# First tiles and weight chunks in halves, thirteen low parts on GpSimd, and a new static order in a hybrid attention block

**Trace summary.** One profiled execution on the slowest core, in us unless ns is written; L12 is line 12 of the kernel. 1 busy time (PEld: TensorE's weight loads), 2 busy tenths in 40 slices (PEclk: granted clock), 3 DMA queues, 4 the chain that ended last, 5 costly groups with the idle time before them and its releaser, 6 DMA issues.

```text
span 318.7 us, 4881 instructions; the slowest of 8 cores (316.6 to 318.7 us)
## 1 busy us (share of the span) xinstructions
PE 304.0 (95%) x1825; PEld 267.6 (84%) x1825; DVE 234.1 (73%) x443; ACT 208.1 (65%) x353; POOL 11.8 (4%) x28
## 2 busy tenths in 40 slices
PE   8689999999999999999999999999999999998992
PEld 6689988889988888888999999889999888777681
DVE  3679944658978867989687858667654557898993
ACT  3689838554554655866864666798745568898833
POOL 1020500000000010000000100000001000000000
PEclk9799999999999999999999999999999999999997
DMA  7859794200301241233513471603460905989911
GB/s 180 292 148 285 181 254 137 68 0 0 121 20 61 70 130 47 74 125 100 156 56 87 120 194 26 193 0 84 124 186 11 229 31 135 298 259 302 287 39 66
DMA packets 16232, 41.24 MB, mean 129 GB/s; under 512 B 1601, under 2 KB 7777, under 8 KB 16082
## 3 DMA queue, kind: packets, MB, share of 16 engines
q1 hardware_dynamic: 14976, 37.23, 40.1%
q0 software_dynamic: 1232, 3.72, 4.6%
q10 hardware_dynamic: 2, 0.00, 0.0%
HBM read 40.42 MB, written 0.52 MB: 128 GB/s over the span
## 4 chain that ended last, share of the span: by engine, by line
PE 75%; DVE 13%; ACT 7%; DMA 2%; issue 2%; SPq 0%; ACTq 0%; DVEq 0%
PE ps L562 19%; PE ps L564 18%; PE ps L563 18%; PE ps L741 5%; PE ps L772 5%; DVE wl L1017 3%; PE ps L728 3%; PE ps L729 3%; DMA raw<-in_w_chunks 2%; DVE xl L1017 2%; PE ps L582 2%; DVE pt L1230 2%; ACT ka L868 1%; ACT wh L837 1%; DVE prob L1224 1%
## 5 line engine op out<-in xcount | busy, mean ns | idle before, releaser
L562 PE MATMUL ps<-wh,xh 128*128 128x256 f32 (+1 forms) x224 | 71.2, 318 | 3.8 <-DVE xl L1168 2.7
L563 PE MATMUL ps<-wl,xh 128*128 128x256 f32 (+1 forms) x224 | 70.0, 312 | 0.0
L564 PE MATMUL ps<-wh,xl 128*128 128x256 f32 (+1 forms) x224 | 69.9, 312 | 0.0
L1017 DVE TENSOR_TENSOR wl<-raw,wh 128x1024 fp32r<-128x1024 f32 x48 | 58.2, 1218 | 10.8 <-ACT wh L837 10.6
L837 ACT ACTIVATE wh<-raw 128x1024 fp32r<-128x1024 f32 x48 | 49.9, 1053 | 19.0 <-PE ps L564 11.8
L562 PE MATMUL ps<-xh,wh 128*128 128x512 f32 (+2 forms) x136 | 52.4, 385 | 0.2 <-DVE wl L1017 0.2
L564 PE MATMUL ps<-xh,wl 128*128 128x512 f32 (+2 forms) x136 | 51.4, 378 | 0.0
L563 PE MATMUL ps<-xl,wh 128*128 128x512 f32 (+2 forms) x136 | 51.3, 377 | 0.0
L562 PEld LDWEIGHTS ps<-wh,xh 128*128 128x128 f32 x224 | 43.2, 193 | 6.4 <-DVE xl L1168 2.9
L564 PEld LDWEIGHTS ps<-wh,xl 128*128 128x128 f32 x224 | 43.2, 193 | 2.3
L563 PEld LDWEIGHTS ps<-wl,xh 128*128 128x128 f32 x224 | 43.2, 193 | 2.0
(11 more groups left out here) (213 smaller groups left out, 464.1 us busy)
## 6 DMA issues: line engine op xcount, KB each, us to landing
raw<-in_w_chunks SPq DMA_DIRECT2D x50, 512.0 KB, 4.8
xt<-in_x SPq DMA_DIRECT2D x8, 512.0 KB, 6.6
over_h<-in_w_chunks SPq DMA_DIRECT2D x6, 512.0 KB, 7.2
over_l<-in_w_chunks SPq DMA_DIRECT2D x6, 512.0 KB, 7.6
w<-in_w POOLq DMA_DIRECT2D x1, 1024.0 KB, 10.4
table<-in_tab_slc POOLq DMA_DIRECT2D x1, 512.0 KB, 5.3
table<-in_tab_dil POOLq DMA_DIRECT2D x1, 512.0 KB, 5.8
x_own<-in_x POOLq DMA_DIRECT2D x1, 512.0 KB, 4.7
```

What stands on the lines that cost most here:

```text
L562: nc.tensor.matmul(dst, lh, rh, start=first, stop=False, skip_group_check=True)
L563: nc.tensor.matmul(dst, lh, rl, start=False, stop=False, skip_group_check=True)
L564: return nc.tensor.matmul(dst, ll, rh, start=False, stop=last, skip_group_check=True)
L1017: nc.vector.tensor_tensor(low, given, high.bitcast(f32), ALU.subtract).then_inc(s_wl, 1)
```

**Starting point.**

| what | before |
|---|---|
| median of 3 runs | 322.92 us (322.42 to 323.65) |
| the profiled execution: time, span of its slowest core | 320.53 us, 318.7 us |
| TensorE matmul busy | 304.0 us (95%) |
| TensorE weight load busy | 267.6 us (84%) |
| VectorE busy | 234.1 us (73%) |
| ScalarE busy | 208.1 us (65%) |
| GpSimd busy | 11.8 us (4%) |
| moved from and to memory | 41.24 MB, mean 129 GB/s |

**Task.**

```python
def hybrid_layer(xn, w_in, ..., w_br_nsa, w_br_dil, w_out):
    proj = jnp.einsum('bsd,dc->bsc', xn, w_in)            # queries, keys, values, gates, z, merge gates
    q_n, kv_n, g_n, z_n, qkv_d, z_d, mg = jnp.split(proj, offs, axis=-1)
    o_nsa = nsa_attention(...).reshape(B, S, NSA_WIDTH) * jax.nn.silu(z_n)      # 8 heads
    o_dil = dilated_attention(...).reshape(B, S, DIL_WIDTH) * jax.nn.silu(z_d)  # 8 heads
    mg = jax.nn.sigmoid(mg.reshape(B, S, 2, D_MODEL))
    merged = (mg[:, :, 0] * jnp.einsum('bsc,cd->bsd', o_nsa, w_br_nsa)
              + mg[:, :, 1] * jnp.einsum('bsc,cd->bsd', o_dil, w_br_dil))
    return jnp.einsum('bsd,de->bse', merged, w_out)

def reference(x, norm_g, w_in, ..., w_out, final_g):
    xn = rmsnorm(x, norm_g[0])
    h = x + hybrid_layer(xn, w_in[0], ...)
    return rmsnorm(h, final_g)
```

**Change tried.** The first two tiles of tokens and the first two chunks of weights are loaded and cut in halves of 512 columns (`HALVED`, `FINE`; `HA`, `LA` are the first half of a chunk's high and low part). For those tiles ScalarE squares the first half and VectorE the second, and both halves are normed, transposed and cut with semaphores of their own. Thirteen chunks, all after item 16, have their low part made by GpSimd (`Wp`) instead of VectorE. The order of the loads and the list `ORDER` are new. Two mask tables are loaded from ScalarE's queue instead of GpSimd's, and the last scaling is split at column 384 instead of 512, with ScalarE's part stored from its own queue.

```diff
 ORDER = """
-F F F NM0 F F F F GB Wl SQ0 F Wh F GC XT0 F F NM1 SQ1 F Wl F VN7:0 F Wh XT1 VN7:1 SQ2 NM2 NM3 SQ3 E VN3:0 XT2 E VN3:1 SQ4 NM4
+SQ0 F F F F F F NM0 F HA F LA GB Wh XT0 GC SQ1 Wl F NM1 F VN7:0 Wh LA Wl HA XT1 F NM2 SQ2 E VN7:1 NM3 SQ3 VN3:0 XT2 NM4 SQ4 VN3:1
...
-S16 Wl Z1:0 Wh Wh Wl PV15 Wl Wh E ZT0 X16 N16
+S16 E Z1:0 Wh Wp Wp Wh ZT0 Wl PV15 Wp Wh X16 N16 Z1:1
...
-S22 T21 Wl PV20 BRnsa.0:0 X22 Wh L21 N22 E Wl BRnsa.0:1 PV21 O21 T22 Wh Wh X23
+S22 Wh T21 Wp PV20 BRnsa.0:0 X22 Wh L21 N22 Wl E O21 BRnsa.0:1 PV21 Wh Wh Wp T22 X23
...
-    Wl O23 Wh BRdil.0:1 G3 Wl BRdil.1:1 Wh Wh Wh BRnsa.1:0 MT0 TB Wl E BRnsa.1:1 Wl E Wh MT1 MT2 WO.1:0 ME0 E Wl ME1 Wl MT3 Wl
-    WO.0:0 WO.0:1 Wh Wh Wl WO.1:1 ME2 Wh Wl WO.0:2 ME3 Wl WO.0:3 Wl WO.1:2 WO.1:3 Wh Wh E E
+    O23 BRdil.0:1 Wh BRdil.1:1 G3 Wl Wh BRnsa.1:0 Wh TB Wl MT0 E BRnsa.1:1 Wl E MT1 Wh ME0 E Wp ME1 WO.1:0 MT2 Wh Wh Wl MT3 WO.0:0
+    Wl WO.1:1 ME2 Wh WO.0:1 Wl Wh WO.0:2 Wl ME3 Wl WO.0:3 WO.1:2 Wh Wl Wh WO.1:3 E E
 """
-LOADS = "x0 w0 x1 w1 x2 x3 w2 x4 x5 w3 x6 x7 w4".split()
+LOADS = "x0 w0 w1 x1 x2 x3 w2 x4 w3 x5 x6 w4 x7".split()
...
+                    if c < FINE:
+                        sp.dma_start(raw[c][:, 0:HALF], w_chunks[c][:, 0:HALF]).then_inc(s_raw_first[c], 16)
+                        sp.dma_start(raw[c][:, HALF:D], w_chunks[c][:, HALF:D]).then_inc(s_raw[RAW[c]], 16)
+                        return
...
+                    if n < HALVED:
+                        sp.dma_start(xt[n][:, 0:HALF], x_v[TILE_ORDER[n]][:, 0:HALF]).then_inc(s_x[n], 16)
+                        sp.dma_start(xt[n][:, HALF:D], x_v[TILE_ORDER[n]][:, HALF:D]).then_inc(s_x_second[n], 16)
+                        continue
...
+                    elif step[0] == "Wp":
+                        c = step[1]
+                        pool.wait_ge(s_wh, c + 1)
+                        given, high, low = cut_operands(c)
+                        nc.gpsimd.tensor_tensor(low, given, high.bitcast(f32), ALU.subtract).then_inc(s_wl_pool, 1)
...
-                            nc.scalar.activation(out_row[:, 0:HALF], out_row[:, 0:HALF], ACT.Copy, scale=fstat[:, 4:5]).then_inc(s_fin_act, 1)
+                            nc.scalar.activation(out_row[:, 0:OUT_ACT], out_row[:, 0:OUT_ACT], ACT.Copy, scale=fstat[:, 4:5]).then_inc(s_fin_act, 1)
+                            act.wait_ge(s_fin_act, 1)
+                            act.dma_start(out[:, 0:OUT_ACT], out_row[:, 0:OUT_ACT]).then_inc(s_out, 16)
...
+                    if n < HALVED:
+                        nc.scalar.activation(ps[:, 6, :], xt[n][:, 0:HALF], ACT.Square, accum_out=stat[:, 0, n:n + 1]).then_inc(s_sq, 1)
+                        act.wait_ge(s_sq, n + 1)
+                        act.wait_ge(s_sq_bias, n + 1)
+                        nc.scalar.activation(stat[:, 1, n:n + 1], stat[:, 0, n:n + 1], ACT.Sqrt, scale=1.0 / D, bias=stat[:, 4, n:n + 1]).then_inc(s_rt, 1)
+                        return
...
+                    if step[0] == "SQ" and step[1] < HALVED:
+                        n = step[1]
+                        dve.wait_ge(s_x_second[n], 16)
+                        nc.vector.tensor_tensor_reduce(ps[:, 7, :], xt[n][:, HALF:D], xt[n][:, HALF:D], 1.0, 0.0, ALU.mult, ALU.add,
+                                                       accum_out=stat[:, 3, n:n + 1]).then_inc(s_sq_second, 1)
+                        dve.wait_ge(s_sq_second, n + 1)
+                        nc.vector.tensor_scalar(stat[:, 4, n:n + 1], stat[:, 3, n:n + 1], 1.0 / D, EPS, ALU.mult, ALU.add).then_inc(s_sq_bias, 1)
```

More of the change, by code:

```diff
@@ L37 @@
 QUARTER = 256
+HALVED = 2
+FINE = 2
+OUT_ACT = 384
 NEG = -1.0e38
@@ L123 @@
 ORDER = """
-F F F NM0 F F F F GB Wl SQ0 F Wh F GC XT0 F F NM1 SQ1 F Wl F VN7:0 F Wh XT1 VN7:1 SQ2 NM2 NM3 SQ3 E VN3:0 XT2 E VN3:1 SQ4 NM4
-    XT3 Wh E Wl VN4:0 NM5 SQ5 Wl Wh GW VN4:1 XT4 SQ6 E VN5:0 VN5:1 SQ7 NM6 NM7 XT5 Wl Wh Q0:0 Wl Wh VN6:0 E VN6:1 XT6 XT7 Wl Wh
-    Wl Wh Q0:1 E Kslc.0:0 E Kslc.0:1 QE0 Kslc.1:0 E Wh QT0 Kslc.1:1 Wl VT:0 VT:1
+SQ0 F F F F F F NM0 F HA F LA GB Wh XT0 GC SQ1 Wl F NM1 F VN7:0 Wh LA Wl HA XT1 F NM2 SQ2 E VN7:1 NM3 SQ3 VN3:0 XT2 NM4 SQ4 VN3:1
+    XT3 Wh VN4:0 E GW Wh Wl E NM5 VN4:1 SQ5 XT4 Wl VN5:0 E VN5:1 NM6 SQ6 XT5 Q0:0 NM7 SQ7 Wl VN6:0 Wh VN6:1 Wl Wh XT6 E XT7 Wl
+    Wh Wl Wh Q0:1 E Kslc.0:0 E Kslc.0:1 QE0 Kslc.1:0 E Wh QT0 Kslc.1:1 Wl VT:0 VT:1
 S0 E VTT N0 Ck.0:0 X0 Ck.1:0 VTE
@@ L147 @@
[L147 to L152 removed]
+S12 E T11 L11 V0.0:0 PV10 N12 V0.0:1 Wl
@@ new lines @@
+S13 Wl X12 Wh E T12 PV11 N13 X13 V0.1:0 L12 V0.1:1 O11
+S14 T13 L13 PV12 X14 N14 Z0:0 E Wh PV13 T14 Wl
+S15 Wl Wh L14 V0.2:0 N15 Wl Z0:1 X15 Wh T15 PV14 L15 V0.2:1 QT1 E V0.3:0 Wh V0.3:1 E QE1 O13
+S16 E Z1:0 Wh Wp Wp Wh ZT0 Wl PV15 Wp Wh X16 N16 Z1:1
+S17 T16 K2.0:0 E L16 X17 K2.0:1 Wh PV16 N17 G0 O15 ZT1 Wh G1
+S18 E T17 K2.1:0 X18 L17 K2.1:1 N18 Wl Wl PV17
+S19 L18 E Wh T18 V1.0:0 Wh V1.0:1 X19 Wp PV18 N19 E T19 Wl Wh Wh
+S20 V1.1:0 Wl MG1:0 Wp X20 E V1.1:1 N20 L19 MG1:1 Wh E Wh
+S21 O17 V1.2:0 V1.2:1 Wp T20 E O19 Wl X21 PV19 K3.0:0 E G2 L20 K3.0:1 K3.1:0 E Wh K3.1:1 Wl V1.3:0 N21 E Wh V1.3:1
@@ L267, in read_schedule @@
             steps.append(("E", next(leaving)))
-        elif word in ("Wh", "Wl"):
+        elif word in ("Wh", "Wl", "Wp"):
             steps.append((word, next(high if word == "Wh" else low)))
@@ L271, in read_schedule @@
             steps.append((word,))
+        elif word in ("HA", "LA"):
+            steps.append((word, sum(step[0] == word for step in steps)))
         else:
@@ L278 @@
 SCHEDULE = read_schedule()
+POOL_CUTS, VECTOR_CUTS = ([step[1] for step in SCHEDULE if step[0] == word] for word in ("Wp", "Wl"))
 assert SCHEDULE.index([step for step in SCHEDULE if step[0] == "U" and BANK[step[1]] == 1][0]) > max(
@@ L366, in program @@
         gates = sbuf("gates", [P, NGATE])
-        stat, eps = sbuf("stat", [P, 3, NT]), sbuf("eps", [P, 1])
+        stat, eps = sbuf("stat", [P, 5, NT]), sbuf("eps", [P, 1])
         smax, negm, lsum, rsum = (sbuf(n, [P, NSTAT]) for n in ("smax", "negm", "lsum", "rsum"))
@@ L371, in program @@
         s_zero, s_zero_dve = sem("s_zero"), sem("s_zero_dve")
-        s_row = sem("s_row")
+        s_x_second = [sem(f"s_x_second{i}") for i in range(HALVED)]
+        s_sq_second, s_sq_bias = sem("s_sq_second"), sem("s_sq_bias")
+        s_raw_first = [sem(f"s_raw_first{c}") for c in range(FINE)]
+        s_wh_first, s_wl_first = sem("s_wh_first"), sem("s_wl_first")
+        s_wl_pool = sem("s_wl_pool")
+        s_row, s_mask = sem("s_row"), sem("s_mask")
         s_g, s_ones, s_spread, s_table, s_const, s_ident, s_gpos, s_tab, s_aug, s_w1, s_w2 = (
@@ L409, in low_cut @@
         def low_cut(c):
-            return s_wl, c + 1
+            return (s_wl_pool, POOL_CUTS.index(c) + 1) if c in POOL_CUTS else (s_wl, VECTOR_CUTS.index(c) + 1)
         def unit_chunk(u, q):
@@ L502, in _ @@
                     load_chunk(c)
-                for h in (1, 0):
-                    sp.wait_ge((s_fin_act, s_fin)[h], 1)
-                    sp.dma_start(out[:, h * HALF:(h + 1) * HALF], out_row[:, h * HALF:(h + 1) * HALF]).then_inc(s_out, 16)
+                sp.wait_ge(s_fin, 1)
+                sp.dma_start(out[:, OUT_ACT:D], out_row[:, OUT_ACT:D]).then_inc(s_out, 16)
                 sp.wait_ge(s_out, 32)
@@ L546, in _ @@
                 nc.gpsimd.memset(prob[:, WCOLS + CP:WCOLS + P], 0.0).then_inc(s_pad, 1)
-                pool.wait_ge(s_max, STAT0[NH])
-                pool.dma_start(table[:, 0:WCOLS + CP], tab_wc_in).then_inc(s_tab, 16)
                 pool.wait_ge(s_s, FIRST_DIL)
                 pool.dma_start(qb[DH:AUG, :, :], slope_in[1]).then_inc(s_slope, 16)
[L552 to L557, removed]
+                for step in SCHEDULE:
+                    if step == ("S", NITEM - 2):
+                        pool.wait_ge(s_s, NITEM - 2)
+                        pool.dma_start(x_own[:, :], x_v[OWN]).then_inc(s_tail, 16)
+                        pool.dma_start(final_gb[:, :], final_g.partition_broadcast(P)).then_inc(s_tail, 16)
+                    elif step[0] == "Wp":
[3 more added lines that the diff above has]
+                        nc.gpsimd.tensor_tensor(low, given, high.bitcast(f32), ALU.subtract).then_inc(s_wl_pool, 1)
             @block.tensor
@@ L569, in turn_tile @@
                         pe.wait_ge(s_ident, 2)
-                        pe.wait_ge(s_xn_half, 1)
+                    if n < HALVED:
+                        pe.wait_ge(s_xn_half, n + 1)
                     else:
@@ L578, in turn_tile @@
                     for k in range(KT):
-                        if n == 0 and k == KT // 2:
+                        if n < HALVED and k == KT // 2:
                             last.then_inc(s_turn_half, 1)
-                            pe.wait_ge(s_xn, 1)
+                            pe.wait_ge(s_xn, n + 1)
                         last = nc.tensor.transpose(ps[:, 2 + 2 * (n % 2) + k // 4, (k % 4) * P:(k % 4 + 1) * P],
@@ L637, in dense @@
                         t = u[1]
```

(56 more changed lines are left out.)

10 lines of the change are left out of this document (3 added, 7 removed).

**Effect.** The edit cost 0.51% of the run time.

The changed kernel is slower: its median is 323.5 us (322.79 to 327.06, 12 runs), that of the kernel before 322.22 us (321.44 to 323.65, 12 runs) beside it. The ratio is 1.0051, with a 95% interval from 1.0033 to 1.0069. On a second chip the same pair gave 322.76 against 320.29 us, a ratio of 1.0073 (1.0045 to 1.0101). The forecast was 320.6 us.

The account below looks back on a forecast made before the run. From about 24 us on TensorE was taken to set the pace. Start 1.7, branch products 0.4 and last scaling 0.2 us sum to 2.3 us, giving 320.6 us, range 318.4 to 323.2 us.

Parts of the forecast that it names:

- The start gives 1.7 us: Start of the kernel: 1.4 us from an earlier first projection, 0.6 us from the second tile, less 0.3 us.
- The first projection was to begin 1.4 us earlier: Start: half the first chunk's cut left behind its landing, gain copy behind the tile; 0.5 + 0.9 = 1.4 us.
- The second tile was to save 0.6 us more: Start: the second tile, in halves, can save about 0.6 us of later waits.
- The 0.3 us taken off for VectorE's added sums: Start: two extra half-tile sums on VectorE, about 0.7 us each, nearly fill it; 0.3 us charged.
- So most of that idle stays: 0.4 us: Branch products: GpSimd's low parts relieve VectorE, but with DMA share 0.96 TensorE's 1.81 us idle mostly stays; 0.4 us gain.
- 0.2 us for the last scaling: End of the kernel: the new split shortens the last scaling from 0.72 to about 0.55 us; 0.2 us gain.
- The rival: GpSimd's slow subtraction holds raw buffers; TensorE waits about 0.5 us for most of thirteen; near 325 us; slower by over 0.5%: 0.13.

Follow-up runs that it names:

- late part alone: Kernel before with only the new order from item 12 on and the thirteen low parts on GpSimd; 320.37 us against 320.55, ratio 0.9999.

**Why the prediction was wrong.**

The main cause of the measured outcome is the new start. It makes TensorE wait twice around the first projection, and its granted clock falls to half on most cores. On 12 of the 14 cores where it fell, in the two profiles of the changed kernel, it fell in the second of these waits or behind it; on the two others, the slowest core of the first profile among them, around the first. With the late part of the change alone, and the old start, the kernel took 0.9999 of the time before (0.9986 to 1.0011). The whole change took 1.0051, and 1.0073 on the second chip. The first attention matmul starts 1.65 us later than before (59.85 against 58.2 us, medians of 8 cores), on the second chip at 59.45 us. On the first chip there was a second cause: the granted clock of cores 4 to 7 fell to 0.81 in several stretches, and from the first attention matmul to the last sum of the output row they took 254.3 to 254.6 us, against 253.1 to 253.2 on cores 0 to 3. How much of the 1.0051 that is, and why that clock fell, is not settled; on the second chip it did not fall there, and the loss was not smaller.

- **"The start gives 1.7 us": the step that failed, and its sign.** It had two terms and a small charge.
  - The first projection was to begin 1.4 us earlier, since the copy of the gain goes behind the tile and only half of a chunk's cut stands ahead. The move is there, but it is 0.45 us by the medians (11.38 to 10.93 us). What ScalarE does between the landing of the whole chunk and the cut of the tile did shrink as forecast, from 1.9 to 0.56 us. What failed is that the sum took the landing as fixed: the chunk was whole at 9.01 us instead of 8.12, 0.9 us later. Its second half had become the fourth transfer of SyncE's queue, where the whole chunk had been the second; that this order is what delays it was not tested by itself.
  - The second tile was to save 0.6 us more. Behind its norm it did: where the clock stayed full, it was 44.6 us from this norm to the first attention matmul, against 45.5 before (medians, in the kernel with filler matmuls in the waits, and in the one with the second tile loaded first and the low part made ahead of that tile's sum). But the norm itself began at 13.82 us, against 12.68, so the term came out as a loss. The new order of loads puts both halves of the second weight chunk ahead of the tile, and each transfer takes SyncE's queue 0.39 to 0.43 us to issue on core 6, so that the tile's last half is issued there at 4.09 us and landed at 11.86 us; the tile was whole at 12.14 us instead of 9.75 (medians of 8 cores). The prediction named neither the order of loads nor the queue, though the diff shows both. With the second tile loaded first again, and nothing else changed, the norm began at 13.01 us and the ratio fell to 1.0023.
  - The 0.3 us taken off for VectorE's added sums missed that these stand in a list. VectorE's sum of the late tile stood ahead of the low part that the first projection needs for its second half: a wait of 1.2 to 2.3 us on all eight cores, 1.66 us on the slowest. With the two exchanged this wait fell to 0.2 us, but TensorE then waited up to 2.0 us for the second tile, and the kernel still took 1.0032 of the time before.
- **What the prediction did not have at all: the clock.** Between 10 and 20 us the granted clock fell on 6 of 8 cores (8 of 8 on the second chip), to 0.50, which is 1.2 instead of 2.4 GHz; before the change it fell on one core of eight. It fell on cores where TensorE had just stood idle for one long wait or for two close together, though not on every such core: two cores of the changed kernel with waits of 1.7, 0.5 and 1.7 us or of 1.7, 0.5 and 1.5 us kept the full clock. Filler matmuls in these two waits, with the data as late as ever, kept the full clock on 7 of 8 cores and brought the kernel from 322.76 to 320.71 us. That is most of its loss of 2.5 us on that chip (322.76 - 320.29), and the ratio left, 1.0024, has an interval that includes 1 (0.9998 to 1.0050). The trace agrees here in direction with the Trainium skill, page "TensorE: Matmul & The Clock Gate", section "What's actually happening", by which activity releases the clock and idling lets it fall back to half. The old list had four filler words between the first tile's transposes and the first projection; the new one has two.
- **"So most of that idle stays: 0.4 us", and 0.2 us for the last scaling: together about right.** The first was the gain in the branch products, where TensorE's idle time was to shrink only a little as the DMA engines are nearly full. From the first attention matmul to the last sum of the output row the changed kernel took 253.1 to 253.2 us on the four cores of the first chip that kept the full clock, against 253.7 to 253.9 before on that chip. With the old start and the new late part it was 253.1, so this 0.6 us comes from the late part. TensorE's idle time between 280 and 300 us is 1.3 to 1.4 us on those four cores, against 1.7 to 2.5 before. The last scaling went from 0.72 to 0.61 us: 0.1 us and not 0.2. In the time of the kernel neither shows: with the late part alone it was the same as before.
- **The rival (GpSimd's low parts hold buffers and make TensorE wait, 325 us) did not happen.** GpSimd needs 2.53 us for one, about twice VectorE's 1.245 us, but none of TensorE's waits was ended by it, on any core, and the late part alone cost nothing. The kernel came out slower by another way than the one that the prediction thought the strongest.

What stays open is how the loss divides between the waits and the clock, as each wait also changes the clock. The halves give no gain on the whole: with the loads and VectorE's order both mended the kernel took 1.0030 (1.0011 to 1.0049) of the time before. In that run VectorE's chain ahead of the second tile's norm (low part 0.68, sum 0.69, reading it 0.14, bias 0.15 us) took more than the earlier first projection had won, and the clock fell on three cores. Whether the 0.9 us gained behind that norm come from the halves or from the new list was not separated. A start with mended order, filled waits and halves at once was not run.

**What to carry to other kernels.**

When work is moved forward at the start of a kernel, first look up when its data lands, as a transfer cut in halves can be whole later than it was (9.01 instead of 8.12 us here). Follow the next tile too: a transfer put ahead of another one, and an instruction put ahead of another one on an engine that takes them in order, move the wait instead of removing it. Read the granted clock in windows of 2 us on every core around each wait of TensorE, since waits like those here, of 1.2 to 2.3 us, can be charged again as half speed behind them, and keep the fillers when a list is rewritten. A place in a list that suits an engine with nothing else to do (GpSimd's low parts here) does not suit a busy one: the same list with VectorE in those places took 12.2 us more (334.99 against 322.76 us).

**What the runs showed of the hardware.**

GpSimd's subtraction of 128 x 1024 float32 values took 2527 ns against VectorE's 1245, a ratio of 2.03. Both are lines of the changed kernel's page (busy time and mean ns after the bar):

```profile
L1077 DVE TENSOR_TENSOR wl<-raw,wh 128x1024 fp32r<-128x1024 f32 x37 | 45.9, 1245 | 6.1 <-ACT wh L874 5.9
...
L585 POOL TENSOR_TENSOR wl<-raw,wh 128x1024 fp32r<-128x1024 f32 x9 | 22.7, 2527 | 84.4 <-ACT wh L874 84.4
```

The Trainium skill, page "GPSIMD Engine Reference", section "Elementwise — side-by-side cycle accounting", states 1.96 for an add with rows of 2048; the trace agrees within 4%. VectorE's own mean for this shape was 1218 ns before the change, 2% less. It was 1218 again with GpSimd's low parts given back to VectorE, and 1244 to 1246 in the kernels that have them on GpSimd.

On the first chip the changed kernel's cores 4 to 7 had a granted clock of 0.86 to 0.90 between 280 and 300 us, and cores 0 to 3 had 1.00. Within that stretch core 6 stood at 0.81 for ten microseconds and more, TensorE being busy throughout:

```profile
285.00:290.00 5.00, 5.00 (x21) 4.16 (x20) 3.61 (x5) 4.36 (x6) 2.67 (x1) 0.81 0.87 215
290.00:295.00 5.00, 5.00 (x25) 4.33 (x24) 2.40 (x5) 3.33 (x6) 2.56 (x1) 0.81 0.98 328
```

This is neither of the two usual levels. The Trainium skill, page "TensorE: Matmul & The Clock Gate", section "Seeing it yourself", states a peak-current limit that takes a whole die to 13/16 of the clock once three of its cores run dense matmuls; 0.81 on the cores of one die alone agrees with that level. By the page it lasts as long as the load does; here it came for 4 to 15 us at a time, and cores 0 to 3, with the same work, kept 1.00. The profile on the second chip did not show it with the same kernel, and why the first did was not settled.
